# Attention of a decoder kernel in two-head units, head 0's products as one run and head 1's as another

## The chip, the cores and the metric

The kernel runs on one core of a Trainium2 chip, in float32. The core has a matrix engine, TensorE (PE; its loads of the stationary operand are listed as PEld), a vector engine, VectorE (DVE), an activation engine, ScalarE (ACT), GpSimd (POOL), and SyncE (SP), which issues transfers. The metric is the device time of one execution in microseconds (us), the median of several runs. Before the change it is 2848.85 us, from three runs between 2848.59 and 2850.70 us.

## The reference

Two decoder layers over 512 tokens of width 1024: the first mixes tokens with a recurrence, the second with native sparse attention. The change is in the attention. For 16 query heads in 4 groups, cut to what matters here:

```python
q_rot = rope(q, pos); scale = HEAD_DIM ** -0.5            # head size 64
s = einsum('bgrqd,bgnd->bgrqn', q_c, k_cmp) * scale       # 31 compressed keys
o_cmp = masked_softmax(s, cmp_end <= t) @ v_cmp
s = einsum('bgrqd,bgqkd->bgrqk', qr_c, k_sel) * scale     # selected blocks: all 8 of 8
o_slc = masked_softmax(s, key_pos <= t) @ v_sel
s = einsum('bgrqd,bgkd->bgrqk', qr_c, kw) * scale         # window of 512
o_win = masked_softmax(s, wmask) @ v_win
o = g[0] * o_cmp + g[1] * o_slc + g[2] * o_win
```

With 512 tokens the selection takes every block and the window reaches back to the first token, so both large branches are causal attention over all keys, with keys and values of their own.

## The kernel before

The program is a row of phases; the ones that the change touches are `phase_kv_q` (keys, values and queries), `phase_compress` (compressed keys and values) and above all `phase_attend`. The attention output goes to `phase_out_norm`, whose first products are at L806.

Heads stand in pairs: head e=0 of a pair has its 64 features in partitions 0 to 63, head e=1 in 64 to 127, so pair f is one 128-partition tile. There are 8 pairs. Each engine runs a loop over the pairs. The query tile of a pair is copied by GpSimd to a fixed place (L1436), and keys and values of a group are moved there by transfers (L1411 to L1424), since the loop needs fixed addresses.

A unit is one head and one branch, `units` in L1400: (e, b) for u = 0 to 3, where b=0 is the selected and b=1 the window branch. In a unit the four query tiles of 128 tokens, m = 0 to 3, see 128, 256, 384 and 512 keys (`width`). They are handled in three items, `items = [(0, 1), (2,), (3,)]`. A unit goes through these steps:

- scores (L1452, TensorE): query tile times keys, 64 features deep, into one of four PSUM banks;
- maxima (VectorE): causal mask added in PSUM (L1618), maximum of the row (L1622), times -scale (L1626);
- exps (L1552, ScalarE): exponential from PSUM to SBUF with the sum of the row;
- normalise (VectorE): reciprocal (L1633), times the gate (L1635), times the probabilities (L1640);
- turn (L1471, TensorE): ten 128x128 transposes into banks 4 to 6;
- evacs (L1570, ScalarE): to the SBUF tile `PT`;
- values (L1482, TensorE): values (64 wide) times `PT`, added up in bank 7 over both branches, then stored (L1576).

The compressed branch of a pair has its own small steps (L1501, L1647 to L1671, L1509, L1491). TensorE's order is written out in `pair`: `compressed_scores, scores(1), turn(0), scores(2), values(0), turn_compressed, scores(3), turn(1), ...`. A step's wait holds back all that stands behind it on its engine. The score products of a unit are issued as a whole, one unit ahead of the transposes of the unit before. VectorE takes all maxima of a unit and then normalises the unit before. Each float32 product is two LDWEIGHTS and two MATMUL records in the trace; a transpose is one of each.

Of the kernel before, what the change touches and what calls it, by code (L numbers as in the profile page):

```python
# [8 lines left out]
F32 = mybir.dt.float32  # L9
F32R = mybir.dt.float32r  # L10
I32 = mybir.dt.int32
ALU = mybir.AluOpType
# [48 lines left out]
class Core:  # L61


    def __init__(self, nc, ctx, io):
# [5 lines left out]
        self.bank = [ctx.enter_context(nc.psum_tensor(f"bank{i}", [P, 512], F32)) for i in range(8)]  # L70
# [1079 lines left out]
def phase_kv_q(k, XT, nxt):  # L1150
# [25 lines left out]
    with nc.Block() as block:  # L1176
# [71 lines left out]
        def _(act):  # L1248
            for t, d in enumerate(dst):
                act.wait_ge(s["full"], t + 1)  # L1250
                act.activation(d, k.bank[t % 4][:, 0:d.shape[1]], ACT.Copy).then_inc(s["free"], 1)
# [19 lines left out]
def phase_compress(k, nxt):  # L1271
# [18 lines left out]
    vc = k.region(8, R8_VC, 256)[0:CMPW, :]  # L1290

    with nc.Block() as block:
# [7 lines left out]
        def _(pe):  # L1300
# [13 lines left out]
            for q in range(NKV):  # L1314
                for h in range(2):
                    last = pe.matmul(k.bank[6][0:NCMP, q * DH:(q + 1) * DH], g[:, 2 + h, q * NCMP:(q + 1) * NCMP],
                                     w2v[:, h, :], start=h == 0, stop=h == 1)
            last.then_inc(s["values"], 1)

        @block.vector  # L1320
        def _(dve):
# [25 lines left out]
            dve.wait_ge(s["values"], 1)  # L1347
            dve.tensor_copy(vc[0:NCMP, :], k.bank[6][0:NCMP, 0:256]).then_inc(s["out"], 1)
# [7 lines left out]
def phase_attend(k):  # L1356
# [10 lines left out]
    A = 17  # L1367
    s = {n: k.sem("att_" + n) for n in (
        "keys_ok", "values_ok", "q_in", "cs", "cadd", "cmax", "csub", "cexp", "czero", "ctotal", "cguard", "crec", "ccoef", "cnorm",
        "cturn", "cevac", "cout", "scores", "masked", "max", "neg", "exp", "turn", "evac", "out",  # L1370
        "rec", "coef", "norm", "stored")}
    keys_in, values_in = k.sem("att_keys_in"), k.sem("att_values_in")
# [7 lines left out]
    vc = k.region(8, R8_VC, 256)[0:CMPW, :]  # L1380
# [3 lines left out]
    Qn, Qr, K2 = k.region(6, 0, T), k.region(6, T, T), [k.region(6, 3328 - T, T), k.region(4, 1536, T)]  # L1384
    Kc = k.region(6, 3328, CMPW)
    Pc = k.region(6, 3392, 256).rearrange("p (e m n) -> p e m n", e=2, m=MT)
    Pc8 = k.region(6, 3392, 256).rearrange("p (i n) -> p i n", i=8)
    V2 = k.region(4, 0, 1024).rearrange("p (b e m c) -> p b e m c", b=2, e=2, m=MT)
    Vc = k.region(4, 1024, 2 * DH)[0:CMPW, :]
    prob = [k.region(6, 1024, 1280), k.slots[1][:, 4096:5376]]  # L1390
# [13 lines left out]
    with nc.Block() as block:  # L1404
        @block.sync
        def _(sp):
            for each in s.values():
                sp.sem_inc(each, A)
# [858 lines left out]
```

## Time and profile before

| | |
|---|---|
| time, median of 3 | 2848.85 us |
| span of the profiled execution | 2847.0 us |
| PE busy in the span | 2532.2 us (89%) |
| DVE busy | 1543.7 us (54%) |
| ACT busy | 1176.9 us (41%) |
| PE in attention, L1452, L1482, L1471 busy | 106.6, 89.7 and 50.6 us |

The profile lists the time in which an engine executes instructions as busy. PE's busy time is the union of pipelined records and includes time at the lower clock. "Granted clock" is the share of TensorE's full 2.4 GHz that it was given: 1.00 or 0.50 (1.2 GHz) at any moment, a mean in between over a stretch. Idle time in brackets names what ended it. The span is 1.85 us shorter than the median of the timed runs.

### The profile page before, as it was taken

The page shows a single profiled execution, that of the slowest core. Times are in us where ns is not written, and L with a number is a line of the kernel's source. Part 1 is how long each engine was busy: PE and PEld are TensorE (multiplying, and loading weights), DVE is VectorE, ACT ScalarE, POOL GpSimd, SP SyncE. Part 2 cuts the span into 40 slices and gives each one's busy share as a digit, 9 for nine tenths or more (in the row PEclk, how much of TensorE's full clock was granted, in tenths as well). Part 3 has the DMA queues.
Part 4 walks back from the last instruction along what each step waited for, and adds up shares of the span by engine and source line. Part 5 has one row for each costly group of instructions (what it writes and reads, how often), then busy time and mean ns, then how long its engine had stood idle before and what let it go on. Part 6 is the DMA issues. An engine that isn't in the chain of part 4 may idle for free. (4 is left out here: it accounts for less than half of the span.)

```text
span 2847.0 us, 40120 instructions
## 1 busy us (share of the span) xinstructions
PE 2532.2 (89%) x13225; PEld 1875.5 (66%) x13225; DVE 1543.7 (54%) x2442; ACT 1176.9 (41%) x1816; POOL 283.4 (10%) x296
## 2 busy tenths in 40 slices
PE   8994599999889999979998999948999999999939
PEld 3441499999248888834654444437888988888823
DVE  3005755554433443231135666338998998989942
ACT  5104223222114442101003544117888888888820
POOL 0003534242010000010000000020000000000020
PEclk9995799999799999989997888968999999999969
DMA  3200000000202333222231000029999999999931
GB/s 137 89 30 0 1 0 0 0 0 0 111 30 89 98 98 92 80 107 86 89 94 70 0 15 0 1 67 371 356 356 351 363 346 353 367 347 358 345 133 67
DMA packets 103056, 391.21 MB, mean 137 GB/s; under 512 B 16096, under 2 KB 16672, under 8 KB 98848
## 3 DMA queue, kind: packets, MB, share of 16 engines
q1 hardware_dynamic: 97088, 370.11, 36.1%
q0 software_dynamic: 5920, 20.46, 2.0%
q8 instruction: 30, 0.49, 0.1%
q14 instruction: 18, 0.15, 0.0%
HBM read 374.20 MB, written 12.07 MB: 136 GB/s over the span
## 5 line engine op out<-in xcount | busy, mean ns | idle before, releaser
L2012 DVE TENSOR_TENSOR moe_lo<-moe_raw,moe_hi 128x1024 fp32r<-128x1024 f32 x506 | 605.2, 1221 | 85.8 <-ACT moe_hi L1966 83.9
L1966 ACT ACTIVATE moe_hi<-moe_raw 128x1024 fp32r<-128x1024 f32 x506 | 532.6, 1059 | 126.4 <-PE bank L1957 64.5
L1939 PE MATMUL bank<-moe_hi,moe_gh 128*128 128x256 f32 x1320 | 376.4, 285 | 24.5 <-DVE moe_h L2021 16.1
L1940 PE MATMUL bank<-moe_lo,moe_gh 128*128 128x256 f32 x1320 | 372.0, 282 | 0.0
L1941 PE MATMUL bank<-moe_hi,moe_gl 128*128 128x256 f32 x1320 | 371.7, 282 | 0.0
L1939 PEld LDWEIGHTS bank<-moe_hi,moe_gh 128*128 128x128 f32 x1320 | 249.8, 189 | 31.3 <-DVE moe_h L2021 21.8
L1940 PEld LDWEIGHTS bank<-moe_lo,moe_gh 128*128 128x128 f32 x1320 | 249.8, 189 | 0.6
L1941 PEld LDWEIGHTS bank<-moe_hi,moe_gl 128*128 128x128 f32 x1320 | 250.0, 189 | 0.0
L999 DVE TENSOR_TENSOR ffn_lo<-ffn_raw,ffn_hi 128x1024 fp32r<-128x1024 f32 x66 | 80.9, 1225 | 205.9 <-ACT ffn_hi L970 205.9
L460 PE MATMUL bank<-slot_a 128*128 128x128 f32 (+1 forms) x1216 | 161.6, 278 | 0.0
L970 ACT ACTIVATE ffn_hi<-ffn_raw 128x1024 fp32r<-128x1024 f32 x66 | 70.0, 1061 | 192.9 <-PE bank L946 103.5
L460 PEld LDWEIGHTS bank<-slot_a 128*128 128x128 f32 x1216 | 146.4, 192 | 4.6
L944 PE MATMUL bank<-ffn_xh,ffn_hi 128*128 128x512 f32 x352 | 137.8, 392 | 8.2 <-DVE ffn_xl L1005 8.2
L945 PE MATMUL bank<-ffn_xh,ffn_lo 128*128 128x512 f32 x352 | 137.6, 391 | 0.0
L946 PE MATMUL bank<-ffn_xl,ffn_hi 128*128 128x512 f32 x352 | 137.4, 390 | 0.0
L646 ACT ACTIVATE arena_a<-bank 128x512 f32<-128x512 f32 (+1 forms) x96 | 53.0, 562 | 171.8 <-PE bank L460 171.8
L1452 PE MATMUL bank<-arena_b 64*128 64x128 f32 (+3 forms) x256 | 106.6, 561 | 15.3 <-ACT arena_b L1552 8.7
L1233 PE MATMUL bank<-arena_b,slot_b 128*128 128x512 f32 x256 | 110.4, 592 | 1.6 <-PEq L104 1.6
L248 PE MATMUL bank<-arena_a,slot_a 128*128 128x512 f32 x256 | 110.2, 592 | 0.0
L1957 PE MATMUL bank<-moe_hi,moe_th 128*128 128x512 f32 x330 | 105.2, 400 | 0.0
L1957 PE MATMUL bank<-moe_lo,moe_th 128*128 128x512 f32 x330 | 103.8, 395 | 0.0
L1957 PE MATMUL bank<-moe_hi,moe_tl 128*128 128x512 f32 x330 | 103.8, 395 | 0.0
(330 smaller groups left out, 4347.4 us busy)
## 6 DMA issues: line engine op xcount, KB each, us to landing
moe_raw<-in_m_up SPq DMA_DIRECT2D x341, 512.0 KB, 5.8
moe_raw<-in_m_down SPq DMA_DIRECT2D x165, 512.0 KB, 6.6
ffn_raw<-in_w_up SPq DMA_DIRECT2D x44, 512.0 KB, 3.6
slot_a<-in_w_rkv SPq DMA_DIRECT2D x6, 2048.0 KB, 7.5
ffn_raw<-in_w_down SPq DMA_DIRECT2D x22, 512.0 KB, 3.5
rows_y<-moe_y POOLq DMA_DIRECT2D x15, 512.0 KB, 6.6
slot_b<-in_w_kv SPq DMA_DIRECT2D x6, 1024.0 KB, 4.9
slot_a<-in_w_o_a SPq DMA_DIRECT2D x2, 2048.0 KB, 11.0
```

Of the source, the lines that this page charges most:

```text
L248: last = pe.matmul(k.bank[n % 8][0:a.shape[1], :], a, b, start=i == 0, stop=i == len(lhs) - 1)
L460: last = pe.matmul(bank[:, q, 0:width] if width == P else bank[:, q, :], a(q), b(q), start=i == 0, stop=i == len(terms) - 1)
L944: pe.matmul(bank, hi[half][:, w], xh[:, kk, :], start=kk == 0, stop=False)
L945: pe.matmul(bank, lo[half][:, w], xh[:, kk, :], start=False, stop=False)
L946: last = pe.matmul(bank, hi[half][:, w], xl[:, kk, :], start=False, stop=kk == KT - 1)
L1233: last = pe.matmul(bank[:, :], w[:, kk, o * P:(o + 1) * P], XT[:, kk, :], start=kk == 0, stop=kk == KT - 1)
L1939: pe.matmul(out, gh[:, cols], wh[:, w], start=first, stop=False)
L1940: pe.matmul(out, gh[:, cols], wl[:, w], start=False, stop=False)
L1941: last = pe.matmul(out, gl[:, cols], wh[:, w], start=False, stop=end)
L1957: last = pe.matmul(k.bank[2 + i][:, :], a[:, cols], w[u % RING][:, i * 512:(i + 1) * 512], start=x == 0 and a is th and w is hi, stop=x == ...
L1966: act.activation(hi[u % RING][:, :], raw[u % RING][:, :], ACT.Copy).then_inc(s["hi"], 1)
L2012: dve.tensor_tensor(lo[u % RING][:, :], raw[u % RING][:, :], f32(hi[u % RING][:, :]), ALU.subtract).then_inc(s["lo"], 1)
```

## The change

`phase_attend` is written anew without loops. A unit u is now a pair of heads and one branch (u = 2 * pair + b), so there are 16 units instead of 32.

- TensorE reads queries, keys and values where they are. The copies by GpSimd and the transfers by SyncE are gone.
- The scores of an item go to a pair of banks, one bank for each head: first all products of head 0, then all of head 1. So do the values: four products of head 0 into partitions 0 to 63 of bank 6 or 7, then four of head 1 into 64 to 127. Each head has its own semaphore (`scored`, `valued`).
- VectorE no longer masks in PSUM. The queries carry the factor -scale from `phase_kv_q`, and one fused operation (`lowest`, L1584) adds a mask, writes the masked scores to SBUF and takes the minimum of the row; it compiles to two instructions, the operation and a 128x1 read of its result. The exponential (L1526) works in SBUF.
- Both heads' transposes go to one pair of banks and are evacuated by one instruction.
- The compressed branch is done for four pairs at once, twice: scores at u=0 and 5 (L1480), transposes at u=2 and 7 (L1490), its product per pair (L1470). For this, `phase_compress` computes the compressed values four times, in four groups of 32 partitions.
- The score banks and the transpose banks are the same three pairs, used in turn, so the order is written item by item.

```diff
+            for j in range(NQ):                                  # phase_compress
+                for q in range(NKV):
+                    for h in range(2):
+                        last = pe.matmul(k.bank[6][32 * j:32 * j + NCMP, q * DH:(q + 1) * DH],
+                                         g[:, 2 + h, q * NCMP:(q + 1) * NCMP], w2v[:, h, :], start=h == 0, stop=h == 1)
+                last.then_inc(s["values"], 1)
...
+            def scores(u, i):
...
+                for e in range(2):
+                    for m in items[i]:
+                        rows = slice(64 * e, 64 * e + 64)
+                        last = pe.matmul(pair[score_pair[i]][:, e, col[m]:col[m] + width[m]],
+                                         qr[rows, f, m * P:(m + 1) * P], keys[b][rows, f // NQ, 0:width[m]],
+                                         start=True, stop=True)
+                        if m == items[i][-1]:
+                            last.then_inc(scored[e], 1)
+
+            def turn(u, i):
+                pe.wait_ge(s["norm"], 8 * u + seen[i])
+                if i and u + 1 < U:
+                    pe.wait_ge(s["lowest"], 8 * (u + 1) + seen[i - 1])
...
+            def values(u):
+                f, b = u // 2, u % 2
+                pe.wait_ge(s["evac"], 4 * u + 4)
...
+                for e in range(2):
+                    for kb in range(MT):
+                        c = (2 * (f // NQ) + e) * DH
+                        last = pe.matmul(out[f % 2][64 * e:64 * e + 64, kb * P:T], vals[b][:, kb, c:c + DH],
+                                         PT[u % 2][:, e, kb, kb * P:T], start=b == 0 and kb == 0, stop=False)
+                        if kb == MT - 1:
+                            last.then_inc(valued[e], 1)
...
+            for u in range(U):                                   # TensorE's order
+                if u + 1 < U:
+                    scores(u + 1, 0)
+                turn(u, 0)
+                if u + 1 < U:
+                    scores(u + 1, 1)
+                turn(u, 1)
+                if u in first_at:
+                    compressed_scores(u, first_at[u])
+                if u in turn_at:
+                    turn_compressed(u, turn_at[u])
+                if u:
+                    values(u - 1)
+                if u >= 3 and u % 2 == 1:
+                    compressed_values((u - 3) // 2)
+                if u + 1 < U:
+                    scores(u + 1, 2)
+                turn(u, 2)
...
+            def lowest(u, i):
+                for e in range(2):
+                    for m in items[i]:
+                        dve.wait_ge(scored[e], 3 * u + i + 1)
...
+            for u in range(U):                                   # VectorE's order
+                if u + 1 < U:
+                    lowest(u + 1, 0)
+                coefficients(u)
+                normalise(u, 0)
+                if u + 1 < U:
+                    lowest(u + 1, 1)
+                normalise(u, 1)
+                if u in first_at:
+                    compressed_add(first_at[u])
+                if u + 1 < U:
+                    lowest(u + 1, 2)
+                normalise(u, 2)
```

The order of instructions shows it. TensorE before, the transposes of a pair's first unit and the scores two units on (`const` is the identity, REGISTER_ALU prepares a wait):

```order
L1471 MATMUL bank<-const,arena_b 128x128 x3
L1461 REGISTER_ALU
L1471 MATMUL bank<-const,arena_b 128x128 x3
L1459 REGISTER_ALU
L1471 MATMUL bank<-const,arena_b 128x128 x4
L1452 MATMUL bank<-arena_b 128x128
L1452 MATMUL bank<-arena_b 128x256
L1449 REGISTER_ALU
L1452 MATMUL bank<-arena_b 128x384
L1449 REGISTER_ALU
L1452 MATMUL bank<-arena_b 128x512
```

Ten transposes stand together, then the four score products of one head.

TensorE now, where a unit begins: the third item's transposes of the unit before, then the first item (tiles 0 and 1) of the next unit's scores for head 0 and head 1, and the first item's transposes:

```order
L1448 MATMUL bank<-const,slot_b 128x128 x8
L1429 MATMUL bank<-arena_b 128x128
L1429 MATMUL bank<-arena_b 128x256
L1429 MATMUL bank<-arena_b 128x128
L1429 MATMUL bank<-arena_b 128x256
L1448 MATMUL bank<-const,arena_b 128x128 x6
```

The scores of a unit are now cut in three, each followed by six or eight transposes of the unit before.

TensorE further on in the same unit, from the second item's scores to the third item's transposes (L1460 are the values of the unit before it):

```order
L1429 MATMUL bank<-arena_b 128x384 x2
L1448 MATMUL bank<-const,arena_b 128x128 x6
L1460 MATMUL bank<-arena_b 64x512
L1460 MATMUL bank<-arena_b 64x384
L1460 MATMUL bank<-arena_b 64x256
L1460 MATMUL bank<-arena_b 64x128
L1460 MATMUL bank<-arena_b 64x512
L1460 MATMUL bank<-arena_b 64x384
L1460 MATMUL bank<-arena_b 64x256
L1460 MATMUL bank<-arena_b 64x128
L1429 MATMUL bank<-arena_b 128x512 x2
L1448 MATMUL bank<-const,arena_b 128x128 x8
```

The eight value products, head 0's four and head 1's four, stand between the second item's transposes and the third item's scores.

VectorE before, the end of the maxima of one unit (L1618, L1622, L1626) and the whole normalise of another (L1633 to L1640; ISA here is a wait):

```order
L1618 TENSOR_TENSOR bank<-bank,const 128x128
L1622 TENSOR_REDUCE arena_b<-bank 128x1
L1624 REGISTER_ALU
L1626 TENSOR_SCALAR arena_b<-arena_b 128x1
L1633 RECIPROCAL arena_b<-arena_b 128x4
L1634 REGISTER_ALU
L1635 ISA
L1635 TENSOR_TENSOR arena_b<-arena_b,small 128x4
L1640 TENSOR_SCALAR slot_b<-slot_b,arena_b 128x128
L1640 TENSOR_SCALAR slot_b<-slot_b,arena_b 128x256
L1640 TENSOR_SCALAR slot_b<-slot_b,arena_b 128x384
L1640 TENSOR_SCALAR slot_b<-slot_b,arena_b 128x512
```

A unit is normalised in one run of four, after all maxima that stand ahead of it.

VectorE now, the second and third item of a unit (L1584 is `lowest` of the next unit, its two instructions for each head, L1604 is normalise):

```order
L1584 ISA arena_b<-bank,arena_b 128x384
L1584 ISA arena_b 128x1
L1584 ISA arena_b<-bank,arena_b 128x384
L1584 ISA arena_b 128x1
L1604 TENSOR_SCALAR slot_b<-slot_b,arena_b 128x384 x2
L1584 ISA arena_b<-bank,arena_b 128x512
L1584 ISA arena_b 128x1
L1584 ISA arena_b<-bank,arena_b 128x512
L1584 ISA arena_b 128x1
L1604 TENSOR_SCALAR slot_b<-slot_b,arena_b 128x512 x2
```

`lowest` of an item now stands ahead of normalise of the same item, so normalise of the third item stands behind the scores that TensorE issues after the values.

## Rows read from the trace of the kernel before

**Rows 1.** Stretches: us, busy (instructions) per engine, granted clock, DMA share, GB/s.
```profile
1512.90:1806.10 293.20, 273.95 (x1057) 144.75 (x1057) 180.16 (x608) 144.48 (x431) 8.19 (x14) 0.82 0.02 6
1753.60:1776.90 23.30, 21.05 (x99) 11.29 (x98) 10.15 (x34) 11.84 (x34) 1.17 (x2) 1.00 0.00 0
1777.00:1787.20 10.20, 9.84 (x22) 5.06 (x23) 9.39 (x33) 5.33 (x19) 0.00 (x0) 0.50 0.01 2
```

**Rows 2.** Timeline, clock 1.00: start, us, engine, line, operation, count [idle before].
```profile
1760.52 1.31 PE L1471 MATMUL bank<-const,arena_b 128*128 128x128 f32 x10
...
1761.76 1.07 PE L1491 MATMUL bank<-slot_b,arena_b 32*64 32x512 f32 x2
...
1762.76 2.37 PE L1482 MATMUL bank<-arena_b 128*64 128x512 f32 x8
...
1765.06 2.42 PE L1452 MATMUL bank<-arena_b 64*128 64x128 f32 x8
...
1766.01 0.43 DVE L1618 TENSOR_TENSOR bank<-bank,const 128x256 f32<-128x256 f32 x1 [4.11 <-PE bank L1452]
```

**Rows 3.** The same timeline where the clock was 0.50.
```profile
1512.94 4.63 PE L1452 MATMUL bank<-arena_b 64*128 64x128 f32 x8 [6.62 <-SPq L1416]
...
1514.63 0.43 DVE L1618 TENSOR_TENSOR bank<-bank,const 128x256 f32<-128x256 f32 x1 [7.86 <-PE bank L1452]
...
1740.63 2.39 PE L1471 MATMUL bank<-const,arena_b 128*128 128x128 f32 x10 [0.47 <-DVE arena_b L1640]
...
1742.95 4.91 PE L1452 MATMUL bank<-arena_b 64*128 64x128 f32 x8
...
1747.80 4.53 PE L1482 MATMUL bank<-arena_b 128*64 128x512 f32 x8
...
1752.26 1.44 PE L1509 MATMUL bank<-const,arena_b 128*32 128x128 f32 x8
```

**Rows 4.** The timeline before and as the clock fell (the last row is at 0.50).
```profile
1774.90 1.77 PE L1452 MATMUL bank<-arena_b 64*128 64x384 f32 x4 [1.21 <-ACT arena_b L1552]
...
1776.11 0.18 DVE L1633 RECIPROCAL arena_b<-arena_b 128x4 f32<-128x4 f32 x1 [1.49 <-ACT arena_b L1552]
...
1776.76 1.27 DVE L1640 TENSOR_SCALAR arena_b<-arena_b 128x128 f32<-128x128 f32 x4
...
1777.36 2.39 PE L1471 MATMUL bank<-const,arena_b 128*128 128x128 f32 x10 [0.69 <-DVE arena_b L1640]
```

**Rows 5.** VectorE groups by shape, attention: busy us, mean ns of one.
```profile
L1622 DVE TENSOR_REDUCE arena_b<-bank 128x1 f32<-128x512 f32 x32 | 22.1, 692 | 1.1
...
L1622 DVE TENSOR_REDUCE arena_b<-bank 128x1 f32<-128x384 f32 x32 | 17.8, 557 | 1.1
...
L1622 DVE TENSOR_REDUCE arena_b<-bank 128x1 f32<-128x256 f32 x32 | 13.2, 414 | 0.0
...
L1626 DVE TENSOR_SCALAR arena_b<-arena_b 128x1 f32<-128x1 f32 x64 | 9.8, 154 | 2.2
...
L1622 DVE TENSOR_REDUCE arena_b<-bank 128x1 f32<-128x128 f32 x32 | 9.3, 291 | 1.1
```

**Rows 6.** The timeline where products of the two heads follow each other.
```profile
1554.12 1.21 PE L1501 MATMUL bank<-arena_b 64*128 64x32 f32 x13
...
1555.06 0.37 PE L1452 MATMUL bank<-arena_b 64*128 64x128 f32 x1
...
1555.17 0.27 PE L1501 MATMUL bank<-arena_b 64*128 64x32 f32 x1
```

**Rows 7.** The timeline around the start and the end of attention.
```profile
1504.40 1.92 PE L1316 MATMUL bank<-small,arena_b 128*31 128x64 f32 x16
...
1506.36 0.41 DVE L1348 COPY arena_b<-bank 31x256 f32<-31x256 f32 x1 [1.38 <-PE bank L1316]
...
1508.28 1.17 POOL L1436 COPY arena_b<-arena_b 128x512 f32 x2 [266.60 <-SPq L1408]
...
1806.08 16.12 PE L806 MATMUL bank<-slot_b,arena_b 128*128 128x512 f32 x37 [1.03 <-PEq L1404]
```

More of the change, by code:

```diff
@@ L1346, in _ @@
                 dve.tensor_copy(kc[64 * e:64 * e + 64, :, 0:NCMP], keys[64 * e:64 * e + 64, :, e, :]).then_inc(s["out"], 1)
-            dve.wait_ge(s["values"], 1)
-            dve.tensor_copy(vc[0:NCMP, :], k.bank[6][0:NCMP, 0:256]).then_inc(s["out"], 1)
+            dve.wait_ge(s["values"], NQ)
+            for j in range(NQ):
+                each = slice(32 * j, 32 * j + NCMP)
+                dve.tensor_copy(vc[each, :], k.bank[6][each, 0:256]).then_inc(s["out"], 1)
         @block.scalar
@@ L1366, in phase_attend @@
     nc = k.nc
[L1367 to L1372, printed above, removed]
     qn, qr = k.act(2), k.act(3)
@@ L1534, in _ @@
-            scores(0, 0)
-            with pe.Fori(0, KT - 1) as f:
-                pair(f, True)
-            pair(KT - 1, False)
+                        last = pe.transpose(pair[1][:, e, m * P:(m + 1) * P],
+                                            Pc[:, e, NQ * m:NQ * m + NQ, :].rearrange("p b n -> p (b n)"), k.c("ident"))
+                last.then_inc(s["cturn"], 1)
+            for i in range(3):
+                scores(0, i)
+            for u in range(U):
[16 more added lines that the diff above has]
+                turn(u, 2)
@@ new lines, in exps @@
+            def exps(u, i):
+                n = 8 * u + (seen[i - 1] if i else 0)
+                for e in range(2):
+                    for m in items[i]:
+                        n += 1
+                        mine = prob[u % 2][e][:, at_p[m]:at_p[m] + width[m]]
+                        act.wait_ge(s["lowest"], n)
+                        act.activation(mine, mine, ACT.Exp, bias=low[u % 2][:, 4 * e + m:4 * e + m + 1], scale=-1.0,
+                                       accum_out=total[u % 2][:, 4 * e + m:4 * e + m + 1]).then_inc(s["exp"], 1)
@@ new lines, in lowest @@
+            def lowest(u, i):
+                for e in range(2):
+                    for m in items[i]:
+                        dve.wait_ge(scored[e], 3 * u + i + 1)
+                        if u >= 2:
+                            dve.wait_ge(s["turn"], 3 * (u - 2) + i + 1)
+                        dve.tensor_tensor_reduce(
+                            prob[u % 2][e][:, at_p[m]:at_p[m] + width[m]],
+                            pair[score_pair[i]][:, e, col[m]:col[m] + width[m]], mask[:, T - width[m]:T], 1.0, 3e38,
+                            ALU.add, ALU.min, low[u % 2][:, 4 * e + m:4 * e + m + 1]).then_inc(s["lowest"], 1)
```

427 lines of the change are left out of this document (175 added, 252 removed).

## The prediction

> **What bounds the kernel now.** I read the page first: TensorE is busy for 89% of the span, VectorE for 54%. The attention stretch, by windows, is 293.2 us long, from the first score product to the first product of the next phase, and TensorE is busy in it for 274 us at a mean granted clock of 0.82 [rows 1, 7]; VectorE is busy for 180 and ScalarE for 144. So TensorE bounds it, and its clock decides with it: the same stretch holds times at 1.00 and at 0.50 [rows 1]. Then the timeline of one pair at each level, for the price of every step at both [rows 2, 3], and the place where the clock falls: there TensorE had waited 1.21 us and then 0.69 us around short bursts [rows 4]. The order of instructions says how the steps will be chained.
>
> **What is removed.** Much goes: the query copies, the transfers, a mask pass in PSUM. They lie beside TensorE's work except at the start, so I count only that. There 6.2 us lie between the end of the copy at 1506.77 and the first score product at 1512.94; 1.5 of them, up to 1508.28, is the step between phases and stays [rows 3, 7]. That is -4.6. Against it the compressed values are made four times: 16 records took 1.92 us, 48 more cost 5.8 one behind the other, or 2.8 if the four groups overlap at 0.059 us a record (below); I take the middle, 4.3. Three more copies at 0.41 make 1.2 [rows 7]. Sum for the start: +0.9 us.
>
> **The new chain.** The orders of TensorE and VectorE are chained to each other item by item. After normalise of item 2 (counting from 0) of unit u-1, TensorE does its eight transposes and then the scores of item 0 of u+1; VectorE has nothing else to do, since its next instruction, `lowest` of that item, waits for these scores. Then TensorE waits while VectorE does `lowest`, the coefficients and normalise of item 0. Then six transposes and the scores of item 1 on TensorE with VectorE waiting; `lowest` and normalise of item 1 with TensorE waiting; six transposes, all values of u-1 and the scores of item 2; `lowest` and normalise of item 2. What TensorE could do meanwhile is queued behind a wait. So in a unit the two engines' times are added. In the kernel before the scores of a whole unit were ahead of that wait, and this is how TensorE kept busy.
>
> TensorE's share of one unit, at full clock and at half:
> - Transposes. Ten with the change to another kind of product take 1.24 us (1760.52 to 1761.76) and 2.32 (1740.63 to 1742.95) [rows 2, 3]. The difference, 1.08, is what the clock scales, and 0.16 is the change. Twenty with three changes: 2.64 and 4.8.
> - Scores. VectorE starts 0.95 us after the first of them at full clock (1765.06 to 1766.01) and 1.69 at half (1512.94 to 1514.63), after 128 and 256 columns in two records each, 768 in all [rows 2, 3]. Item 1 has 2 x 384, the same. Item 2 has 1024 columns, a third more of the part that scales (0.74): 1.20 and 2.19. VectorE begins with head 0, and what head 1 takes lies beside that. Sum 3.10 and 5.57.
> - Values. Eight records of one head last 2.30 us to the next product (1762.76 to 1765.06) and 4.46 (1747.80 to 1752.26) [rows 2, 3]. Do the two heads' runs overlap? For different rows of the array the trace shows it: the 16 records of L1501, eight of each head, began at 1554.12; the first L1452, of head 0, began at 1555.06, before head 1's records were through, and L1501 records began after it [rows 6]. So a record is passed on every 0.94/16 = 0.059 us, and a second head starts as soon as the first head's are passed on. The values differ in columns, which no row shows. Bounds: overlapped, 8 x 0.059 = 0.47 more than one head, 2.77 and 4.93; in a row, 2.16 and 4.32 more (the scaling part), 4.46 and 8.78. I take the first, by the nearest row.
>
> Sum: 8.5 us at full clock, 15.3 at half. Hand-overs from VectorE cost nothing more: normalise began at 1776.76 and the transposes 0.60 later, when the first two of its four can be done [rows 4].
>
> The Trainium skill says something else on overlap ("TensorE: Matmul & The Clock Gate", section "The mechanism"): matmuls start and end strictly in program order, only weight loads are pulled ahead. The trace disagrees for row groups, as L1452 stands behind all of L1501 in the program. By that rule a run of head 0 would hold head 1 back, and the values would be the longer bound; that is the second rival.
>
> VectorE's share. `lowest` does not occur in the trace. Its nearest rows are the reductions from PSUM, 0.291, 0.414, 0.557 and 0.692 us for the four widths: twice their sum is 3.91. Its read of 128x1 is like L1626, 0.154 busy and about 0.10 on the queue: 8 x 0.10 = 0.8 [rows 5]. I take 4.7. Bounds: 3.9 if reads are hidden, 7.8 if the fused operation passes twice over the elements, as an add and a reduction would. Coefficients: 0.65 (1776.11 to 1776.76). Normalise: 1.27 for four, 2.54 [rows 4]. Sum 7.9.
>
> A unit: 16.4 us at full clock, 23.2 at half; before, 36.7 (293.2/8) for a pair, which is two of the new units, so 18.3.
>
> **The sum.** From the end of normalise item 0 of unit 0 to that of unit 14 there are 14 such units: 229.6 and 324.8. The start up to there (first scores, `lowest` of unit 0, then item 0 of unit 1): 9.2 and 9.9. The rest of unit 14: 10.9 and 16.1. The end, where TensorE runs alone (28 transposes, two units' values, two compressed products, an evacuation and a store): 13.6 and 22.9. Compressed products on the path, six: 6.6 and 12 (one took 1.00 with its change, the second head 0.1 more [rows 2]). Compressed scores, 64 records at 0.059, twice: 7.6, and 14 at half clock. VectorE's compressed steps beyond its waits: 7.2 and 2.8. Together 285 and 402 us.
>
> Which clock? Before, the clock fell after waits of 1.21 and 0.69 us and came back after 10.2 us of TensorE at 9.84 busy [rows 1, 4]. Now each unit has three waits, of about 3.4 (`lowest` with its reads 1.8, coefficients 0.65, half of a normalise), 2.0 and 2.4 us. One stretch is dense: transposes, values, scores of item 2, about 8 us at half clock. So the clock should fall in every unit and come back in many. I take half of the chain at each level, the middle: 343.5 us. Then 343.5 + 0.9 - 293.2 = +51.2 us. On the span of 2847.0 that is 2898.2; the median lies 1.85 above the span, and with the same distance the time is 2900 us. No other phase changes, and nothing was hidden behind attention: its output is needed at once.
>
> **Rivals.**
> - The clock stays at 0.50. For it: the waits per unit, 7.9 us, are longer than any in the pair before. Against: the dense stretch. 402 instead of 343.5: 2959 us.
> - The values do not overlap. 1.69 us more a unit at full clock, 3.85 at half, times 16, and 0.7 or 1.5 for eight compressed products: 33 and 74, the middle 53: 2953 us.
> - The clock stays at 1.00 (the other side). For it: between the waits TensorE's work is unbroken, and short waits did not lower the clock before. Against: the longest of the new ones is 3.4 us. The place is the chain from `lowest` of item 0 to the scores of item 1; the price is 285 + 0.9 - 293.2 = -7: 2842 us. It decides if under about 6% of the chain is at the low clock (7.3 of the 117 us between the sums).
> - The engines are not chained as I read it, and the busiest sets the time: VectorE, 16 x 7.9 + 20 = 146 us: 2702 us. The written order speaks against it; for it only that units are double.
>
> **How the numbers follow.** My forecast 55%, values in a row 17%, clock low 13%, clock high 10%, not chained 5%. What a measurement can tell from no change here is 0.2%, 5.7 us. Of clock high about half is within that, and a little of the forecast's lower end is too: same 6%. Faster is the other half, the unchained case and a remainder: 12%. Slower 82%. The range, 2846 to 2962, takes in both slow rivals and most of the price of `lowest` (3.1 us a unit above my value is 50 us); it leaves out some 12% below and 6% above.
>
> **What would show it.** In the timeline of a unit: VectorE waits for L1429 three times and TensorE for L1604 three times, by turns; a unit of 16 to 23 us; TensorE busy for half to two thirds of the stretch at a granted clock of 0.65 to 0.85. If L1460 records of head 1 begin about 0.5 us after head 0's, the values overlap. L1584 at 0.3 to 0.7 us confirms VectorE's price. I am wrong if TensorE has no waits over 1 us in a unit, or if the clock is above 0.95 or below 0.55.

## The result and the profile after

The changed kernel takes 2907.78 us (median of 4 runs, 2904.66 to 2909.92) against 2848.72 beside it: a ratio of 1.0201, 95% interval 1.0183 to 1.0219, so 59 us more. The forecast was 2900.

| | before | after |
|---|---|---|
| time, median beside each other | 2848.72 us | 2907.78 us |
| span of the profiled execution | 2847.0 us | 2903.0 us |
| PE busy in the span | 2532.2 us (89%) | 2503.6 us (86%) |
| DVE busy | 1543.7 us (54%) | 1481.9 us (51%) |
| ACT busy | 1176.9 us (41%) | 1158.6 us (40%) |
| PE in attention: scores, values, transposes | 106.6, 89.7, 50.6 us | 69.3, 78.1, 69.0 us |

Every engine works less and the kernel takes longer. The stretch from the first score product to the first product of the next phase, as in [rows 1] (columns as there):

```profile
1514.80:1859.40 344.60, 237.62 (x1008) 131.81 (x1008) 117.37 (x442) 127.10 (x333) 0.00 (x0) 0.70 0.00 1
```

344.6 us instead of 293.2; TensorE is busy for 237.6 of them instead of 274.0, VectorE for 117.4 instead of 180.2. A mean granted clock of 0.70 says that TensorE was at the lower of its two levels for (1.00 - 0.70) / 0.50 = 60% of the time. The attention alone makes 51.4 of the 56 us between the spans. Its start shrank by 1.5 us (below). The other 6 us lie ahead of it (3.4) and behind it (2.6), and what makes them up was not followed further. In the later traces attention starts between 1511 and 1520 us, with the same program ahead of it, so some us of either sign are chance there.

Who waited for whom in attention, longest first (engine, tile, line, the releaser; us in total, times, longest):

```profile
DVE arena_b L1584 <- PE bank L1429: 97.9, 22, 10.5
DVE slot_b L1584 <- PE bank L1429: 95.9, 21, 9.5
PEld bank L1448 <- DVE arena_b L1604: 77.1, 24, 4.9
...
PE bank L1448 <- DVE arena_b L1604: 55.3, 24, 4.2
PE bank L1448 <- DVE slot_b L1604: 47.9, 21, 4.2
```

VectorE waited 43 times for scores (L1429), 194 us; TensorE 45 times for normalised probabilities (L1604), 103 us. Three waits of each kind in each of 16 units would be 48. One unit in order of time, most rows left out:

```profile
1585.68 1.09 PE L1448 MATMUL bank<-const,arena_b 128*128 128x128 f32 x8 [2.19 <-DVE arena_b L1604]
...
1586.70 1.66 PE L1429 MATMUL bank<-arena_b 64*128 64x128 f32 x8
...
1588.38 0.29 DVE L1584 CUSTOM_DVE_ANT_0 arena_b<-bank,arena_b 128x128 f32<-128x128 f32 x1 [2.76 <-PE bank L1429]
...
1589.94 1.01 DVE L1604 TENSOR_SCALAR slot_b<-slot_b,arena_b 128x128 f32<-128x128 f32 x4
...
1591.00 1.54 PE L1448 MATMUL bank<-const,slot_b 128*128 128x128 f32 x6 [2.64 <-DVE slot_b L1604]
...
1594.16 0.56 DVE L1584 CUSTOM_DVE_ANT_0 arena_b<-bank,arena_b 128x384 f32<-128x384 f32 x1 [3.21 <-PE bank L1429]
...
1595.92 1.54 PE L1448 MATMUL bank<-const,slot_b 128*128 128x128 f32 x6 [1.79 <-DVE slot_b L1604]
...
1597.39 5.36 PE L1460 MATMUL bank<-arena_b 128*64 128x512 f32 x16
...
1603.69 1.13 PE L1429 MATMUL bank<-arena_b 64*128 64x512 f32 x4
...
1604.85 0.69 DVE L1584 CUSTOM_DVE_ANT_0 arena_b<-bank,arena_b 128x512 f32<-128x512 f32 x1 [8.99 <-PE bank L1429]
...
1608.83 1.23 PE L1429 MATMUL bank<-arena_b 64*128 64x128 f32 x6
```

The brackets alternate between the engines: transposes and scores while VectorE waits, `lowest` (L1584) and normalise (L1604) while TensorE waits, three times, and in the third VectorE stands still for 8.99 us behind the values (L1460) and, in this unit, a compressed product of 1.0 us. From one scores-of-item-0 to the next is 22.1 us.

### The profile page after: what moved, and what is told of

Same layout as the page of the kernel before. It is cut to its first block and busy times, and to the rows that moved or that the text cites. A ratio compares the mean times of both kernels' runs of the same rounds, so it can differ in the third digit from the quotient of the medians.

```text
span 2903.0 us, 39038 instructions
## 1 busy us (share of the span) xinstructions
PE 2503.6 (86%) x13225; PEld 1868.6 (64%) x13225; DVE 1481.9 (51%) x2279; ACT 1158.6 (40%) x1717; POOL 272.2 (9%) x280
## 5 line engine op out<-in xcount | busy, mean ns | idle before, releaser
L1931 PE MATMUL bank<-moe_hi,moe_gh 128*128 128x256 f32 x1320 | 376.2, 285 | 24.7 <-DVE moe_h L2013 16.1
L1000 DVE TENSOR_TENSOR ffn_lo<-ffn_raw,ffn_hi 128x1024 fp32r<-128x1024 f32 x66 | 80.9, 1225 | 205.7 <-ACT ffn_hi L971 205.7
L867 POOL TENSOR_SCALAR small<-small 128x1 f32<-128x1 f32 x16 | 21.0, 1313 | 1241.5 <-DVE small L851 1241.5
```

The lines of the kernel that those rows point to most:

```text
L1931: pe.matmul(out, gh[:, cols], wh[:, w], start=first, stop=False)
```

## What was tested

The theory (A): the orders of the two engines close a chain item by item, so their times add, and TensorE's part is stretched by the low clock. The rivals: (B) an engine's own work or the clock by itself sets the time; and, for the parts, whether the value products of the two heads overlap. A closer look at the values before the first experiment, in the last unit, where the clock was 1.00 (L1460 alone, two stretches of its run: us, PE busy with the records that lie in it, PEld):

```profile
1853.43:1854.98 1.55, 1.55 (x4) 0.60 (x5) 1.00 0.00 0
1854.98:1857.40 2.42, 2.38 (x13) 1.21 (x11) 1.00 0.00 0
```

In the first 1.55 us only four records run, all of head 0; head 1's first begins 1.56 us after head 0's, with the fifth of head 0's eight. So the heads overlap for the last part of head 0's run only, and the run lasts 3.93 us: between the 2.77 and the 4.46 of the prediction's bounds.

All twelve in one view; "attention" is the stretch as above, in the one profiled execution, and the clock is its mean. That execution can lie off the median: it was 3 us below it for the changed kernel, 11 below for experiment 1 and 6 above for experiment 5. Ratios are to the kernel before, with the 95% interval.

| kernel | median us | ratio | attention us | PE busy in it | clock |
|---|---|---|---|---|---|
| after | 2907.8 | 1.0201 [1.0183, 1.0219] | 344.6 | 237.6 | 0.70 |
| 1 values by turns | 2869.2 | 1.0069 [1.0051, 1.0087] | 303.1 | 192.8 | 0.75 |
| 2 scores ahead of values | 2840.1 | 0.9958 [0.9944, 0.9973] | 284.3 | 205.7 | 0.81 |
| 3 VectorE work added | 2929.0 | 1.0271 [1.0257, 1.0285] | 370.4 | 244.0 | 0.66 |
| 4 heads' scores in series | 2963.4 | 1.0389 [1.0373, 1.0405] | 403.8 | 320.5 | 0.64 |
| 5 TensorE's waits filled | 2849.6 | 0.9997 [0.9988, 1.0006] | 292.5 | 266.7 | 0.93 |
| 6 = 1 and 2 | 2828.0 | 0.9916 [0.9903, 0.9930] | 267.7 | 185.8 | 0.77 |
| 7 reordered | 2741.6 | 0.9618 [0.9605, 0.9631] | 185.6 | 155.0 | 0.90 |
| 8 reordered, values in runs | 2757.9 | 0.9670 [0.9657, 0.9683] | 196.9 | 173.2 | 0.95 |
| 9 heads' values in series | 2912.6 | 1.0218 [1.0204, 1.0232] | 353.7 | 247.1 | 0.73 |
| 10 values in runs of two | 2866.9 | 1.0053 [1.0039, 1.0067] | 311.0 | 201.8 | 0.72 |
| 11 reordered again | 2734.3 | 0.9596 [0.9583, 0.9609] | 176.3 | 151.1 | 0.92 |
| 12 all by turns | 2874.9 | 1.0078 [1.0065, 1.0091] | 313.2 | 203.6 | 0.72 |

### Experiment 1: the values by turns

```
 def values(u):
-    for e in range(2):
-        for kb in range(MT):
+    for kb in range(MT):
+        for e in range(2):
```

> Only the order of the sixteen value products of a unit changes: by turns head 0, head 1 for each key block, in place of head 0's four and then head 1's four. Theory A (TensorE and VectorE wait for each other item by item, and the values stand on that chain; in the changed kernel head 1's run is held back until few records of head 0 are left): the values of a unit go from 3.86 us at full clock to about 2.2 to 2.5 us, and from about 5 to about 4.4 at the lower clock, so 0.6 to 1.5 us a unit less, 10 to 24 us in 16 units: 2884 to 2898 us against 2908. Theory B (the values are not what the chain waits for, or column groups pass one after the other whatever the order): 2908, and the run of values still 3.9 us. Theory C (column groups overlap only at a run's end): by turns makes it worse, over 4 us a unit, 2912 or more.

38.6 us less than the changed kernel, more than the 10 to 24 expected. The step itself came as expected; two executions of L1460 in the last units:

```profile
1804.41 2.37 PE L1460 MATMUL bank<-arena_b 128*64 128x512 f32 x16
1806.72 1.07 PE L1470 MATMUL bank<-arena_b 32*64 32x512 f32 x4
...
1809.93 2.37 PE L1460 MATMUL bank<-arena_b 128*64 128x512 f32 x16 [1.11 <-ACT arena_b L1543]
```

Sixteen records take 2.37 us, exactly what eight of one head took before [rows 2]: full overlap. That is 1.56 us less at full clock, and more at the lower one; I had set the saving at the lower clock too small (0.6 us). All sixteen runs of values together:

```profile
L1460 PE MATMUL bank<-arena_b 128*64 128x512 f32 (+3 forms) x256 | 47.8, 523 | 1.1 <-ACT arena_b L1543 1.1
```

47.8 us busy, against 78.1 in the changed kernel: 30 us less, the larger part of the gain. The values were on the chain, and the order of the heads decided whether they overlap.

### Experiment 2: the third item's scores ahead of the values

```
+                if u + 1 < U:
+                    scores(u + 1, 2)
                 if u:
                     values(u - 1)
                 ...
-                if u + 1 < U:
-                    scores(u + 1, 2)
                 turn(u, 2)
```

> Scores of the next unit's third item are issued ahead of the values of the unit before, not behind them; nothing else. Theory A: VectorE's reductions of that item (1.23 us) and its two normalisations (0.83 us) and the handover then lie beside the values (3.9 us and more), so 2.1 to 2.5 us less in each of 15 units: 31 to 38 us less, 2870 to 2877 us, and VectorE's wait for that item falls from about 9 us to about 5. Theory B (TensorE's own work at its clock sets the time): 2908 within 5 us.

67.7 us less, twice the expected. The mechanism is there to see:

```profile
1692.81 1.13 PE L1429 MATMUL bank<-arena_b 64*128 64x512 f32 x4
...
1693.87 3.93 PE L1460 MATMUL bank<-arena_b 128*64 128x512 f32 x16
1693.97 0.69 DVE L1584 CUSTOM_DVE_ANT_0 arena_b<-bank,arena_b 128x512 f32<-128x512 f32 x1 [2.02 <-PE bank L1429]
...
1695.19 0.88 DVE L1604 TENSOR_SCALAR slot_b<-slot_b,arena_b 128x512 f32<-128x512 f32 x2
...
1698.73 1.09 PE L1448 MATMUL bank<-const,slot_b 128*128 128x128 f32 x8
```

VectorE's 2.1 us from 1693.97 to 1696.07 lie beside the values, and the transposes behind them have no bracket: one of TensorE's three waits is gone. An engine's own work doesn't set the time, since every engine has the same instructions as before. About half of the gain is more than the wait's own length. It goes with the clock, whose mean went from 0.70 to 0.81 (time at the low level from 60% to 38%): TensorE was busy for 32 us less with the same products. What the expectation had left out is that a wait that goes can also give clock back.

### Experiment 3: more work for VectorE

Ahead of each unit's coefficients stand two additions of 128x512 whose result nobody reads:

```
+                for each in (k.region(4, 1536, T), k.region(7, 3328, T)):
+                    dve.tensor_tensor(each, mask, mask, ALU.add).then_inc(s["spare"], 1)
                 dve.reciprocal(coef[u % 2], total[u % 2])
```

> Two additions of 128x512 in SBUF (about 0.6 us each, 1.2 together) are added to VectorE's work ahead of each unit's coefficients, 16 times; nobody reads their result. Theory A: their whole duration is added to the chain, 16 x 1.2 = 19 us: 2924 to 2930 us. Theory B (TensorE or its clock sets the time and VectorE has room, busy 117 of 345 us): no change, 2908 within 4 us.

The group of them, by shape:

```profile
L1595 DVE TENSOR_TENSOR arena_b<-arena_b 128x512 f32<-128x512 f32 x32 | 20.6, 685 | 0.2 <-ACT slot_b L1526 0.2
```

20.6 us of work were added and the time rose by 21.2. VectorE is busy for a third of attention, and still work added ahead of its coefficients is on the path in full.

### Experiment 4: the two heads' scores in series

```
                 for e in range(2):
+                    if e == 1:
+                        pe.wait_ge(scored[0], 3 * u + i + 1)
                     for m in items[i]:
```

> Head 1's score products of each item wait until head 0's are done, so that the two heads don't overlap. Theory A as predicted (head 1's scores lie beside VectorE's reductions of head 0, so their overlap is worth little): 0.1 to 0.5 us an item at 48 items, 5 to 24 us more: 2913 to 2932 us. Rival (the overlap of the row groups carries the scores, and VectorE waits for both heads): the whole of head 1's products, 0.65 + 0.65 + 0.86 us a unit at full clock and twice that at the lower one, 35 to 69 us more: 2943 to 2977 us.

55.6 us more, as the rival had it (35 to 69) and not the theory (5 to 24). VectorE did wait for head 1:

```profile
1847.50 0.69 DVE L1586 CUSTOM_DVE_ANT_0 slot_b<-bank,arena_b 128x512 f32<-128x512 f32 x1 [7.39 <-PE bank L1431]
1848.68 0.69 DVE L1586 CUSTOM_DVE_ANT_0 slot_b<-bank,arena_b 128x512 f32<-128x512 f32 x1 [0.48 <-PE bank L1431]
...
1855.51 0.29 DVE L1586 CUSTOM_DVE_ANT_0 arena_b<-bank,arena_b 128x128 f32<-128x128 f32 x1 [1.06 <-PE bank L1431]
...
1862.42 0.56 DVE L1586 CUSTOM_DVE_ANT_0 arena_b<-bank,arena_b 128x384 f32<-128x384 f32 x1 [1.14 <-PE bank L1431]
```

0.48, 1.06 and 1.14 us in a unit between head 0's reductions and head 1's, 16 x 2.7 = 43 us. The rest goes with a lower clock (0.64), which is argued and not tested. In the changed kernel these three waits are absent, since both heads' scores start 0.006 to 0.013 us from each other. So the prediction's "what head 1 takes lies beside that" was the wrong reason for a right price: head 1's scores are free because they lie beside head 0's scores. In series they would not be, as VectorE is through with head 0 before TensorE has brought head 1, at full clock (the wait of 0.48 us) and at the low one (1.06 and 1.14).

### Experiment 5: TensorE's waits filled

```
+            def hold(u, i, count):
+                ...
+                for _ in range(count):
+                    pe.matmul(out[f % 2][:, 0:P], mask[:, 0:P], k.c("ident"), start=u % 2 == 1 and i < 2,
+                              stop=u % 2 == 1 and i < 2)
             def turn(u, i):
+                if 0 < u < U - 1:
+                    hold(u, i, (10, 6, 8)[i])
                 pe.wait_ge(s["norm"], 8 * u + seen[i])
```

> In each of the three places of a unit where TensorE waits for VectorE's normalisation, 10, 6 and 8 products of 128 columns by a matrix of zeros are issued first (0.21 us each at full clock, so 2.1, 1.3 and 1.7 us in waits of about 2.6, 1.8 and 2.9 us); they add zero to the output bank. Theory A (TensorE's own share of the chain is stretched because its clock falls in a low-activity chain; the low clock holds 205 of the 343 us): the granted clock of the attention goes to 0.95 or more and the units to about 16 us (8.5 + 1.1 for the values held back, + 6.4 VectorE): about 262 us plus start and compressed part, 270 to 290, in all 2835 to 2860 us. Rival (the low clock is what the waits leave and costs nothing by itself, or the added products only lengthen the way to the transposes): 2908 to 2950 us.

58 us less than the changed kernel: 2849.6. TensorE executes 336 products more (672 records) and the kernel is faster. The clock's mean in attention is 0.93. A unit, at full clock throughout:

```profile
1753.75 3.93 PE L1470 MATMUL bank<-arena_b 128*64 128x512 f32 x16
1757.61 1.13 PE L1429 MATMUL bank<-arena_b 64*128 64x512 f32 x4
1758.67 2.05 PE L1440 MATMUL bank<-const,arena_b 128*128 128x128 f32 x16
...
1760.00 0.88 DVE L1614 TENSOR_SCALAR arena_b<-arena_b 128x512 f32<-128x512 f32 x2
1760.93 1.09 PE L1458 MATMUL bank<-const,arena_b 128*128 128x128 f32 x8 [0.21 <-DVE arena_b L1614]
1761.95 0.93 PE L1429 MATMUL bank<-arena_b 64*128 64x128 f32 x8
1762.82 2.50 PE L1440 MATMUL bank<-const,arena_b 128*128 128x128 f32 x20
1765.53 0.87 PE L1458 MATMUL bank<-const,slot_b 128*128 128x128 f32 x6 [0.21 <-DVE slot_b L1614]
```

Behind each group of filling products (L1440) TensorE still waits for VectorE, 0.21 us, and its transposes start 0.05 us after VectorE's last operation ends (1760.88 to 1760.93), as without the filling (1585.62 to 1585.68). So the chain is what it was, 16.1 us from one run of values to the next (1753.75 to 1769.84), and only the clock is different. This prices the clock by itself at 58 us in this kernel. That it is nearly the 59 us by which the change made the kernel slower is partly chance, since the kernel before did not have the clock of 0.93 either, but 0.82.

### Experiment 6: both orders together

> The value products by turns of heads (the first experiment, 38 us less) and the third item's scores ahead of the values (the second, 68 us less) together. Theory A: with the values beside VectorE's 2.1 to 2.5 us, the first 2.3 us of values are hidden, so the turns shorten only what sticks out: 3.9 - 2.3 = 1.6 us a unit, nearly all that they saved alone, 0 to 1.5 us a unit below the second experiment: 2815 to 2840. Additive rival: 38 + 68, 2802. Rival that both save the same time: 2840.

2828.0, 12 us below experiment 2, in the range, far from the additive 2802: once VectorE's work lies beside the values, shortening them gives only the part that sticks out.

### Experiments 7 and 8: the chain opened

No instruction is changed, only the order in which each engine has them. In a unit TensorE issues scores 0 and 1 of the next unit, the values of the one before, transposes 0 and 1, scores 2, transposes 2. VectorE: `lowest` 0 and 1, coefficients, all of normalise, `lowest` 2.

```
 # TensorE
                     scores(u + 1, 0)
+                    scores(u + 1, 1)
+                if u:
+                    values(u - 1)
                 ...
                 turn(u, 0)
-                if u + 1 < U:
-                    scores(u + 1, 1)
                 turn(u, 1)
 # VectorE
                     lowest(u + 1, 0)
+                    lowest(u + 1, 1)
                 coefficients(u)
                 normalise(u, 0)
-                if u + 1 < U:
-                    lowest(u + 1, 1)
                 normalise(u, 1)
+                normalise(u, 2)
```

ScalarE's order follows (both exponentials ahead of the copies of transposes 0 and 1, the third behind that of transposes 2). In experiment 7 the values stand by turns, in 8 as head 0's run and head 1's.

> Same instructions as the changed kernel, the values by turns, in another order on each engine, so that no engine waits twice in a unit for the other: TensorE scores of items 0 and 1 of the next unit, values of the unit before, transposes 0 and 1, scores 2, transposes 2; VectorE reductions 0 and 1, coefficients, all normalisations, reduction 2; ScalarE in the order in which these end. Theory A (the chain through TensorE and VectorE item by item is the whole loss; no engine's own work is): the unit falls to the busiest engine's, TensorE about 8.2 us and ScalarE about 8, so 9 to 12 us with handovers, 150 to 200 us for the attention against 343: 2710 to 2765 us, and the clock stays at 1.00 for most of it. Theory B (TensorE's busy time of 238 us at its low clock sets it): attention at least 238 us, 2800 us or more.

> As the reordered kernel, but with the value products in the change's own order, head 0's run and then head 1's. Theory A: TensorE is now near the bound, so its values still count, 1.5 us a unit at full clock, up to 24 us more than by turns; where the reordered kernel waits for ScalarE instead, 0 to 10 us more. Rival (the order of heads matters only where the chain is closed): the same within 3 us.

Experiment 7 took 2741.6 us: 166 less than the changed kernel and 109 less than the kernel before, within the expected range. Attention took 185.6 us at a mean clock of 0.90. VectorE's waits for scores in it are down to these:

```profile
DVE slot_b L1582 <- PE bank L1429: 22.6, 13, 4.7
DVE arena_b L1582 <- PE bank L1429: 22.4, 13, 5.8
```

45 us, against 194. With the values in the change's own runs (experiment 8) attention took 196.9: so of the 344.6 us, 148 were the chain and what it did to the clock. These runs cost the reordered kernel 16 us against turns (intervals apart), 1 us a unit: TensorE, busy for 173 of the 197 us, is now the busiest engine by far, and most of the 1.56 us by which its values are longer counts.

### Experiment 9: the two heads' values in series

```
                 for e in range(2):
+                    if e == 1:
+                        pe.wait_ge(valued[0], u + 1)
                     for kb in range(MT):
```

> Head 1's value products wait until head 0's are done, in each of 16 units. Theory A (values on the chain, heads overlapping only for the last records of head 0): head 1 begins at 2.4 us after head 0 at full clock, not at 1.56, so the run takes 4.7 to 4.9 us, not 3.9, 0.9 us x 16 = 14 us, and with the clock's answer seen in the other experiments (each us added to the chain cost 1 to 1.7 us) 14 to 25: 2922 to 2933 us. Rival (the values are beside VectorE's work): 2908. Rival (the two heads' overlap was worth a whole run, as the prediction had it): 35 us or more.

```profile
1863.11 4.79 PE L1462 MATMUL bank<-arena_b 128*64 128x512 f32 x16 [1.11 <-ACT arena_b L1545]
```

The run grew from 3.93 to 4.79 us, as expected; that is 14 us in 16 units. The time grew by 5 only, where 14 to 25 were expected: the intervals overlap those of the changed kernel, while the mean clock went up from 0.70 to 0.73. A denser TensorE got the higher level more often and paid part of it back. That reading is argued from the two numbers and not tested. In a run of values the changed kernel had 0.86 us of overlap left, about a third of the 2.42 us between series (4.79) and turns (2.37). In the time, 43 us lie between full overlap (experiment 1, 2869.2) and none (this one, 2912.6), and the changed kernel stands near the far end.

### Experiment 10: values in runs of two products

Head 0's first two key blocks, head 1's, head 0's last two, head 1's.

```
-                for e in range(2):
-                    for kb in range(MT):
+                for e, kb in [(e, kb) for half in (0, 2) for e in range(2) for kb in (half, half + 1)]:
```

> The value products in runs of two: head 0's first two key blocks, head 1's first two, head 0's last two, head 1's last two. Theory A (the second column group's products are held until about three records of the group ahead of them in program order are left; a run of two products is four records): head 1 begins one record after head 0, 0.4 to 0.6 us, and the whole run takes 2.4 to 3.0 us at full clock, near the 2.4 of strict turns: 2865 to 2885 us. Rival (a group switch waits until the other's run is nearly drained, each time): 3.3 us or more and 2890 us or more.

```profile
1821.40 2.43 PE L1460 MATMUL bank<-arena_b 128*64 128x512 f32 x16 [1.11 <-ACT arena_b L1543]
```

2.43 us, and 2866.9 in all. Head 1's first record began 0.014 us behind head 0's first, not one record later as I expected: it passed three records of head 0 that stand ahead of it. With eight records ahead it was held for 1.56 us, until the fifth of them began. The two runs fit one reading: a record may start beside the other head's once at most four of that head's records ahead of it are left, counting the one that begins at that moment. Lengths between four and eight were not tried.

### Experiment 11: a better order

VectorE's second `lowest` goes behind coefficients and normalise of items 0 and 1, and ScalarE's second exponentials behind the first copy:

```
                     lowest(u + 1, 0)
-                    lowest(u + 1, 1)
                 coefficients(u)
                 normalise(u, 0)
                 normalise(u, 1)
+                if u + 1 < U:
+                    lowest(u + 1, 1)
                 normalise(u, 2)
```

> The reordered kernel once more, with VectorE's second reduction behind the coefficients and the first two normalisations (that reduction is 0.96 us on the way to the transposes there), and ScalarE's second exponentials behind the copy of the first transposes. Theory A: units fall from about 9.0 us to 8.3 to 8.8 us, 4 to 11 us less than the reordered kernel: 2731 to 2738 us. Rival (ScalarE, busy 7.5 us of each 9, is the bound and only its order matters): the same within 2 us, 2740 to 2744, or later where the exponentials now come late.

2734.3 us, 7 less again, in the range. It is the fastest of all: 4.0% below the kernel before. Of its 17.5 us for two units:

```profile
1641.98 2.38 PE L1460 MATMUL bank<-arena_b 128*64 128x512 f32 x16
...
1645.29 1.53 PE L1448 MATMUL bank<-const,slot_b 128*128 128x128 f32 x12
...
1647.12 1.13 PE L1429 MATMUL bank<-arena_b 64*128 64x512 f32 x4 [0.31 <-ACT arena_b L1542]
...
1648.18 1.09 PE L1448 MATMUL bank<-const,slot_b 128*128 128x128 f32 x8
...
1649.21 0.93 PE L1429 MATMUL bank<-arena_b 64*128 64x128 f32 x8
```

In this stretch TensorE has short waits for ScalarE's copies (L1542) and none for VectorE.

### Experiment 12: scores by turns too

The same exchange of the two loops in `scores`, with the values by turns.

> Scores and values both by turns of heads; the scores differ from the changed kernel only in the first item, whose two tiles of a head are a run of four records, and the other items have one product a head. Theory A, as the runs with the values in pairs and in turns left it (a group's products are held only while more than four records of the group ahead of them are unfinished): a run of four is held by nothing, so the order of heads in the scores costs and gives nothing: the same as with the values alone by turns, 2869 us within 6. Rival (every run of one head holds the other, so the scores pay too): 0.3 to 0.6 us a unit more won, 2860 us or less.

2874.9, within 6 of experiment 1 and not faster. Turns gain nothing where a head's run is four records, as the reading of experiment 10 has it.

## Why the prediction came out, step by step

**The chain.** Confirmed, in the waits (43 and 45 of at most 48), in experiment 3 (20.6 us of work, 21.2 of time) and in 8 (the same instructions, 148 us less in attention once their order is open). The other signs came too: a unit of 22.1 us where 16 to 23 were named and a clock of 0.70 where it was 0.65 to 0.85. TensorE was busy for 69% of the stretch, just above the two thirds.

**VectorE's share, 7.9 us a unit: too high.** The fused operation took 0.29, 0.42, 0.56 and 0.69 us, one pass over the elements, and its read lies hidden:

```profile
L1584 DVE DVE_READ_ACCUMULATOR2_ANT arena_b<- 128x1 f32 x128 | 10.6, 83 | 0.0
L1584 DVE CUSTOM_DVE_ANT_0 slot_b<-bank,arena_b 128x512 f32<-128x512 f32 x16 | 10.4, 688 | 54.2 <-PE bank L1429 54.2
```

83 ns beside the next operation, where I had added 0.10 for each; and the operations start so close behind each other that a unit's `lowest` lasts 1.12, 0.96 and 1.23 us, 3.3 in all. That is below even the lower bound of 3.9. With coefficients 0.44 and normalise 2.64 VectorE's share was 6.4: 1.5 us a unit too much, 24 us.

**The values, 2.77 us at full clock: too low.** This is the step that failed. "A second head starts as soon as the first head's are passed on" holds for the scores and the compressed values (heads 0.006 and 0.007 us apart), where one head has two or four records in a row. It did not hold for eight: 3.86 us to the next product (1853.43 to 1857.29), 1.1 more a unit at full clock, 17 us, and more at the lower one (4.7 to 6.6 us in the units with some of it).

The rows that I transferred [rows 6] already showed this, and I misread them. The 16 records of L1501 are two runs of eight, head 0's and then head 1's, and in the 0.94 us that I divided by 16 only 13 of them had begun. The same stretch in two halves (L1501 alone, the kernel before; us, PE busy with the records that lie in it, PEld):

```profile
1554.11:1554.58 0.47, 0.46 (x4) 0.46 (x5) 1.00 0.00 0
1554.58:1555.06 0.48, 0.48 (x11) 0.48 (x10) 1.00 0.00 0
```

In the first 0.47 us four records begin, in the next nine more (two of the eleven were still under way), which is one run and then two side by side. Head 1's first began with the fifth of head 0's, and L1452's first with the fifth of head 1's, at 1555.06. The same hold on the values, head 0's first four records (1.56 us) and then one head's 2.30, makes 3.86 us, which is what they took. The sign that I had named, head 1's records 0.5 us after head 0's, came out as 1.56. The two errors nearly cancelled, which is luck, and is why 343.5 us were forecast and 344.6 came: the kernel whose values do overlap as the forecast had it is experiment 1, at 2869, 31 us below the forecast.

The Trainium skill's rule on order ("TensorE: Matmul & The Clock Gate", section "The mechanism"), against which I argued, says that matmuls start strictly in program order. The runs agree with neither side wholly: in experiment 10 head 1's first record started ahead of three records that stand before it, and in the changed kernel a long run did hold the other head back. The Trainium skill's "TensorEngine Tiling (Array Packing)", section "Tiling Modes", says that different tiles of the array can load and multiply in parallel; experiment 1 agrees, with 2.37 us for both heads.

**The other TensorE terms.** Scores to VectorE 1.68 us at 0.50 (1586.70 to 1588.38) and 1.16 at 1.00 for the third item (1603.69 to 1604.85), as counted from 0.95, 1.69 and 1.20; six transposes with their change 1.47 at 0.50 (1591.00 to 1592.47), eight 1.02 at 1.00. The scores' reason needs the correction of experiment 4.

**The clock.** "Half of the chain at each level" held, though it was chosen as the middle and not worked out: a chain of 285 and 402 us with half at each would be at the low level for 201 of 343 us, 59%; it was 60%. With the two terms corrected the sums are about 279 and 420: 285 + 16 x (1.1 - 1.5), and 402 + 16 x (2.6 - 1.5), where 2.6 is an estimate (3.86 us stretched as one head's run is, from 2.30 to 4.46, makes 7.5, against 4.93). Half at each makes 349, where 344.6 came. Experiment 5 came out at 292.5 us with a clock of 0.93, that is 14% of the time low, where these sums give 292; and its unit at full clock took 16.1 us, where 16.4 + 1.1 - 1.5 makes 16.0.

**The start.** +0.9 forecast, -1.5 measured: 7.05 us from the compressed values to the first scores (1507.78 to 1514.83) against 8.54 [rows 3, 7]. The 48 records more cost 3.0 us, near the lower bound of 2.8, where I had taken the middle of 4.3:

```profile
1507.78 4.92 PE L1319 MATMUL bank<-small,arena_b 128*31 128x64 f32 x64
1512.73 1.78 DVE L1353 COPY arena_b<-bank 31x256 f32<-31x256 f32 x4 [4.38 <-PE bank L1319]
```

The other 1.2 us are the step between the phases, which I let stay at 1.5: from the last copy (1514.51) to the first scores (1514.83) it is 0.3.

**The rivals.** Clock always low: no, 0.70. Clock high, on the other side: not in this kernel, but experiment 5 made its case, and at 2849.6 it lay where that rival had it, within 8 us. Values in a row: it was priced at 53 us above overlapped ones; experiments 1 and 9 put that at 43, and the changed kernel bears 38.6 of them. So its mechanism was nearer than the forecast's own step, and its time, 2953, was 40 us above that of experiment 9, of which 24 are what VectorE needed less and 10 the smaller price of the overlap. Not chained, 2702: not this kernel; experiments 7 and 11, which open the chain, came near it with 2741.6 and 2734.3.

## What to carry to other kernels

When two engines hand work back and forth in the order in which each has its instructions, follow one unit through both orders: where every hand-over is the other engine's next instruction, their times add, and work on that chain counts in full on either engine, however idle both look. Issue the next unit's products ahead of the wait. And price a wait on TensorE at more than its length where the clock already alternates: opening one of three waits gave 68 us where its length was put at 31 to 38. Let products for different parts of the array alternate in short runs.

## What the hardware did that I had not expected

- Products of two heads for different columns of the array overlap fully when issued by turns (16 records in 2.37 us) or in runs of four records (2.43), partly in runs of eight (3.93), against 4.79 in series. A run of eight records of one head held the other back until its fifth began, for heads in different rows of the array too, in the kernel before (0.47 us).
- Products by a matrix of zeros in TensorE's waits raised the mean granted clock from 0.70 to 0.93 and took 58 us off a kernel whose chain they did not shorten.
- The fused add and minimum on VectorE passes once over its elements at the rate of a plain reduction (0.69 us for 512, as in [rows 5]), and its accumulator read (83 ns) starts together with the next operation and adds nothing to the row of them.
